# Expert layers of a mixture of experts: f32 products replaced by split products, weights kept raw in one buffer

## The edit

Every f32 operand of the expert products is split into a high part (rounded to float32r by ScalarE's copy) and a low part (the difference, also float32r), and a product becomes three: high by low, high by high, low by high. The tokens are now the stationary operand in the first layer too, with 512 columns moving (both first-layer matrices side by side), so the first layer's result must be turned before the second layer. VectorE subtracts for `w13`, the tokens and the activations; GpSimd subtracts for `w2`. The second layer of tile q-1 runs behind the first layer of tile q. The raw weights have one buffer with three parts (two halves of `w13`, one `w2`), in space of other tensors (`c.y`, `c.xa`), loaded anew for each tile once its part is split; the `w13` halves are laid out in HBM so that each is one contiguous run of 8 KB per partition. The gain vectors of the combine phase move into `c.xa`, and its scratch tile is allocated there.

```diff
-        w13 = sb("f_w13", [P, RING, 2, KD, DEXP])
-        w2 = sb("f_w2", [P, RING, 2, D])
...
+        flat = c.y[:, :, :].rearrange("p k t -> p (k t)")
+        w13 = flat[:, 0:4 * D].rearrange("p (c n) -> p c n", c=PARTS)
+        w2 = flat[:, 4 * D:6 * D].rearrange("p (f n) -> p f n", f=2)
...
+        w13_hi, w13_lo = sb("f_w13_hi", [P, SLOTS, 2, 512]), sb("f_w13_lo", [P, SLOTS, 2, 512])
+        w2_hi, w2_lo = sb("f_w2_hi", [P, 2, 2, D]), sb("f_w2_lo", [P, 2, 2, D])
...
         @block.sync
         def _(sp):
             for q in range(SLOT_TILES):
-                i, b = divmod(q, RING)
                 e = sp.value_load(c.owner[0:1, q:q + 1], min_val=0, max_val=NEXP - 1)
-                wait_reuse(sp, ab_ready[b], i)
-                sp.dma_start(w13[:, b], io["w13"][bass.ds(e, 1)].rearrange("o p w k f -> p (o w) k f")).then_inc(w13_in[b], 16)
-                wait_reuse(sp, o_ready[b], i)
-                sp.dma_start(w2[:, b], io["w2"][bass.ds(e, 1)].rearrange("o p k n -> p (o k) n")).then_inc(w2_in[b], 16)
+                for half in range(2):
+                    wait_reuse(sp, w13_split, max(0, PARTS * (q - 1) + 2 * half + 2))
+                    sp.dma_start(w13[:, 2 * half:2 * half + 2].rearrange("p c n -> p (c n)"),
+                                 io["w13"][bass.ds(e, 1), half].rearrange("o p n -> p (o n)")).then_inc(w13_in[half], 16)
+                wait_reuse(sp, w2_split, 2 * q)
+                sp.dma_start(w2[:, :, :].rearrange("p f n -> p (f n)"),
+                             io["w2"][bass.ds(e, 1)].rearrange("o p k n -> p (o k n)")).then_inc(w2_in, 16)
 
         @block.gpsimd
         def _(pool):
+            def gather(q):
+                wait_reuse(pool, x_turned, max(0, 2 * (q - 1)))
+                pool.indirect_dma_start(xg[:, q % 2], None, c.h2, bass.IndirectOffsetOnAxis(ap=c.rows_of[:, q:q + 1], axis=0)).then_inc(x_in[q % 2], 16)
+
+            def low_w2(q):
+                for f in range(2):
+                    pool.wait_ge(w2_hi_set, 2 * q + f + 1)
+                    pool.tensor_tensor(rounded(w2_lo[:, q % 2, f]), w2[:, f], w2_hi[:, q % 2, f], ALU.subtract).then_inc(w2_split, 1)
+            gather(0)
+            gather(1)
             for q in range(SLOT_TILES):
...
+                if 2 <= q + 1 <= LAST:
+                    gather(q + 1)
+                low_w2(q)
...
         @block.tensor
...
+            def first(q):
+                wait_reuse(pe, prod_set, max(0, q - 1))
+                for part in range(PARTS):
+                    slot = (PARTS * q + part) % SLOTS
+                    if part % 2 == 0:
+                        pe.wait_ge(xt_split, 2 * q + part // 2 + 1)
+                    pe.wait_ge(w13_split, PARTS * q + part + 1)
+                    for kk in range(2):
+                        k = 2 * part + kk
+                        for n, (xt, wt) in enumerate(((xt_hi, w13_lo), (xt_hi, w13_hi), (xt_lo, w13_hi))):
+                            mm = pe.matmul(pab[:, q % 2].rearrange("p w f -> p (w f)"), rounded(xt[:, k // 4, k % 4]), rounded(wt[:, slot, kk]),
+                                           start=(k == 0 and n == 0), stop=(k == KD - 1 and n == 2))
+                    mm.then_inc(part_used, 1)
+
+            def second(q):
+                pe.wait_ge(ht_split, q + 1)
+                wait_reuse(pe, out_act, q)
+                wait_reuse(pe, out_dve, q)
+                for f in range(2):
+                    pe.wait_ge(w2_split, 2 * q + f + 1)
+                    for n, (ht, wt) in enumerate(((ht_hi, w2_lo), (ht_hi, w2_hi), (ht_lo, w2_hi))):
+                        for half in range(2):
+                            mm = pe.matmul(po[:, half], rounded(ht[:, f]), rounded(wt[:, q % 2, f, 512 * half:512 * half + 512]),
+                                           start=(f == 0 and n == 0), stop=(f == 1 and n == 2))
+                mm.then_inc(o_ready, 1)
+            turn_x(0)
+            for q in range(SLOT_TILES + 1):
+                if q <= LAST:
+                    first(q)
+                if q >= 1:
+                    turn_h(q - 1)
+                if q + 1 <= LAST:
+                    turn_x(q + 1)
+                if q >= 1:
+                    second(q - 1)
 
         @block.scalar
         def _(act):
...
+            def high_w13(q, part):
+                n = PARTS * q + part
+                if part % 2 == 0:
+                    act.wait_ge(w13_in[part // 2], 16 * q + 16)
+                wait_reuse(act, part_used, max(0, n - SLOTS + 1))
+                act.activation(rounded(w13_hi[:, n % SLOTS].rearrange("p k n -> p (k n)")), w13[:, part], ACT.Copy).then_inc(w13_hi_set, 1)
+
+            def high_w2(q, f):
+                if f == 0:
+                    act.wait_ge(w2_in, 16 * q + 16)
+                    wait_reuse(act, o_ready, max(0, q - 1))
+                act.activation(rounded(w2_hi[:, q % 2, f]), w2[:, f], ACT.Copy).then_inc(w2_hi_set, 1)
...
+            high_x(0)
+            for part in range(PARTS):
+                high_w13(0, part)
+            for q in range(SLOT_TILES + 2):
+                if 2 <= q:
+                    evict(q - 2)
+                for part in range(PARTS):
+                    if q + 1 <= LAST:
+                        high_w13(q + 1, part)
+                    if part == 0 and q >= 2:
+                        store(q - 2)
+                if q <= LAST:
+                    high_w2(q, 0)
+                if 1 <= q <= SLOT_TILES:
+                    high_h(q - 1)
+                if q + 1 <= LAST:
+                    high_x(q + 1)
+                if q <= LAST:
+                    silu(q)
+                    high_w2(q, 1)
...
         @block.vector
         def _(dve):
...
+            def low_w13(q, part):
+                n = PARTS * q + part
+                dve.wait_ge(w13_hi_set, n + 1)
+                dve.tensor_tensor(rounded(w13_lo[:, n % SLOTS].rearrange("p k n -> p (k n)")), w13[:, part],
+                                  w13_hi[:, n % SLOTS].rearrange("p k n -> p (k n)"), ALU.subtract).then_inc(w13_split, 1)
...
-    o["w13"] = w13.reshape(NEXP, 2, KD, P, DEXP).transpose(0, 3, 1, 2, 4)
+    o["w13"] = w13.reshape(NEXP, 2, 2, KD // 2, P, DEXP).transpose(0, 2, 4, 3, 1, 5).reshape(NEXP, 2, P, 4 * D // 2)
```

More of the change, by code:

```diff
@@ L2706, in phase_f_experts @@
     nc, io = c.nc, c.io
-    RING = 2
+    PARTS, SLOTS = 4, 6
+    LAST = SLOT_TILES - 1
     with ExitStack() as ctx:
@@ L2711, in phase_f_experts @@
         sem = semaphores(nc, ctx, "f_")
-        w13 = sb("f_w13", [P, RING, 2, KD, DEXP])
-        w2 = sb("f_w2", [P, RING, 2, D])
-        xg, xt, out = sb("f_xg", [P, RING, D]), sb("f_xt", [P, RING, KD, P]), sb("f_out", [P, RING, D])
-        act_t = sb("f_act", [P, RING, 2, P])
+        flat = c.y[:, :, :].rearrange("p k t -> p (k t)")
+        w13 = flat[:, 0:4 * D].rearrange("p (c n) -> p c n", c=PARTS)
+        w2 = flat[:, 4 * D:6 * D].rearrange("p (f n) -> p f n", f=2)
+        xg = flat[:, 6 * D:8 * D].rearrange("p (b n) -> p b n", b=2)
@@ new lines, in phase_f_experts @@
+        out = flat[:, 8 * D:10 * D].rearrange("p (b n) -> p b n", b=2)
+        h = c.xa[:, :, :].rearrange("p a t -> p (a t)")[:, 3 * D:3 * D + 2 * DEXP].rearrange("p (b n) -> p b n", b=2)
+        w13_hi, w13_lo = sb("f_w13_hi", [P, SLOTS, 2, 512]), sb("f_w13_lo", [P, SLOTS, 2, 512])
+        w2_hi, w2_lo = sb("f_w2_hi", [P, 2, 2, D]), sb("f_w2_lo", [P, 2, 2, D])
+        xt_hi, xt_lo = sb("f_xt_hi", [P, 2, 4, P]), sb("f_xt_lo", [P, 2, 4, P])
+        ht_hi, ht_lo = sb("f_ht_hi", [P, 2, P]), sb("f_ht_lo", [P, 2, P])
@@ L2716, in phase_f_experts @@
         pt = ctx.enter_context(nc.psum_tensor("f_pt", [P, 2, 4, P], F32))
-        pab = ctx.enter_context(nc.psum_tensor("f_pab", [P, RING, 2, 512], F32))
+        ph = ctx.enter_context(nc.psum_tensor("f_ph", [P, 2, P], F32))
+        pab = ctx.enter_context(nc.psum_tensor("f_pab", [P, 2, 2, DEXP], F32))
         po = ctx.enter_context(nc.psum_tensor("f_po", [P, 2, 512], F32))
-        w13_in, w2_in, x_in = ([sem(f"{n}{i}") for i in range(RING)] for n in ("w13_in", "w2_in", "x_in"))
-        turned, ab_ready, o_ready = ([sem(f"{n}{i}") for i in range(RING)] for n in ("turned", "ab_ready", "o_ready"))
@@ L2721, in phase_f_experts @@
-        xt_set, silu_set, prod_set, out_act, out_dve, out_stored = ([sem(f"{n}{i}") for i in range(RING)] for n in (
-            "xt_set", "silu_set", "prod_set", "out_act", "out_dve", "out_stored"))
-        block = ctx.enter_context(nc.Block())
[L2724 to L2736, removed]
+        w13_in, x_in, out_stored = ([sem(f"{n}{i}") for i in range(2)] for n in ("w13_in", "x_in", "out_stored"))
@@ new lines, in phase_f_experts @@
+        w2_in, w13_hi_set, w13_split, w2_hi_set, w2_split = (sem(n) for n in ("w2_in", "w13_hi_set", "w13_split", "w2_hi_set", "w2_split"))
+        x_turned, xt_hi_set, xt_split, part_used, ab_ready = (sem(n) for n in ("x_turned", "xt_hi_set", "xt_split", "part_used", "ab_ready"))
```

(97 more changed lines are left out.)

## The program it belongs to

```python
def hier_moe(h, p):
    Bn, T, D = h.shape
    t = h.reshape(Bn * T, D)
    ...
    combine = jnp.sum(jax.nn.one_hot(expert_id, N_EXPERTS, dtype=jnp.float32) * top_w[..., None], axis=1)
    a = jnp.einsum('nd,edf->nef', t, p['moe_w1'])
    b = jnp.einsum('nd,edf->nef', t, p['moe_w3'])
    act = jax.nn.silu(a) * b * combine[..., None].astype(t.dtype)
    return jnp.einsum('nef,efd->nd', act, p['moe_w2']).reshape(Bn, T, D)
```

## Baseline

| | |
|---|---|
| time, median of 3 runs | 2314.49 us (2310.81 to 2320.63) |
| the profiled execution's own time | 2318.17 us |
| its span | 2316.3 us |
| PE busy | 2015.3 us (87%) |
| DVE busy | 991.6 us (43%) |
| ACT busy | 687.4 us (30%) |
| POOL busy | 441.6 us (19%) |
| mean granted clock of TensorE | 0.922 |

### Its profile

The page is one execution under the profiler, slowest core; times in us unless marked ns, Lnnn a source line. Parts: engine busy times, 40 slices in busy tenths (PEclk is TensorE's granted clock), DMA queues, the critical chain, the costliest instruction groups (busy, mean ns, idle before and its releaser), DMA issues. The chain is left out here.

```text
span 2316.3 us, 56847 instructions
## 1 busy us (share of the span) xinstructions
PE 2015.3 (87%) x24353; PEld 1729.3 (75%) x24353; DVE 991.6 (43%) x2237; ACT 687.4 (30%) x1626; POOL 441.6 (19%) x557
## 2 busy tenths in 40 slices
PE   5999999987839993998989989779898499999986
PEld 2888888857726772998879979768787488888862
DVE  3565555245773325555546545453543300000006
ACT  4101111245645533433424424220222011111113
POOL 0000000007420004444435522113000000000003
PEclk9999999998868985999989989879998699999998
DMA  6233333204114325111111100035321599999967
GB/s 256 91 110 107 118 118 118 100 22 173 65 50 169 138 96 153 47 36 58 36 46 42 41 15 4 19 115 191 121 85 57 197 354 356 354 356 356 358 231 272
DMA packets 114182, 326.00 MB, mean 141 GB/s; under 512 B 18768, under 2 KB 65456, under 8 KB 102704
## 3 DMA queue, kind: packets, MB, share of 16 engines
q1 hardware_dynamic: 81488, 245.83, 29.9%
q0 software_dynamic: 10800, 41.95, 5.0%
q10 hardware_dynamic: 21680, 35.13, 4.4%
HBM read 256.43 MB, written 66.44 MB: 139 GB/s over the span
## 5 line engine op out<-in xcount | busy, mean ns | idle before, releaser
L2778 PEld LDWEIGHTS f_pab<-f_xt,f_w 128*128 128x128 f32 x2240 | 257.2, 193 | 17.4 <-issue 17.4
L2778 PE MATMUL f_pab<-f_xt,f_w 128*128 128x128 f32 x2240 | 257.5, 276 | 0.8 <-ACT f_xt L2808 0.8
L340 PE MATMUL b_ps<-b_h_hi,b_w_lo 128*128 128x512 f32 (+1 forms) x672 | 239.7, 357 | 8.5 <-DVE b_h_lo L414 8.4
L340 PE MATMUL b_ps<-b_h_lo,b_w_hi 128*128 128x512 f32 (+1 forms) x672 | 238.9, 355 | 0.0
L340 PE MATMUL b_ps<-b_h_hi,b_w_hi 128*128 128x512 f32 (+1 forms) x672 | 238.4, 355 | 0.0
L340 PEld LDWEIGHTS b_ps<-b_h_hi,b_w_lo 128*128 128x128 f32 x672 | 128.0, 190 | 26.4 <-issue 8.6
L2034 DVE TENSOR_TENSOR q_zz<-d_two_i,q_pn 128x128 f32<-128x128 f32 x400 | 100.4, 284 | 108.3 <-PE q_pn L1887 107.2
L340 PEld LDWEIGHTS b_ps<-b_h_hi,b_w_hi 128*128 128x128 f32 x672 | 127.9, 190 | 17.7
L340 PEld LDWEIGHTS b_ps<-b_h_lo,b_w_hi 128*128 128x128 f32 x672 | 128.1, 191 | 17.3
L2793 PE MATMUL f_po<-f_w,f_act 128*128 128x512 f32 x280 | 129.0, 603 | 3.8 <-issue 1.0
L2832 DVE TENSOR_TENSOR f_act<-f_act,f_pab 128x256 f32<-128x256 f32 x35 | 14.8, 421 | 256.7 <-ACT f_act L2813 256.7
(11 more groups left out here) (483 smaller groups left out, 4642.5 us busy)
## 6 DMA issues: line engine op xcount, KB each, us to landing
f_w<-in_w SPq DMA_DIRECT2D x35, 2048.0 KB, 9.8
f_w<-in_w SPq DMA_DIRECT2D x35, 1024.0 KB, 10.0
ys_scratch<-f_out ACTq DMA_DIRECT2D x35, 512.0 KB, 9.0
b_wmod<-in_w_mod ACTq DMA_DIRECT2D x16, 1024.0 KB, 7.0
w_first<-in_w_in SPq DMA_DIRECT2D x14, 1024.0 KB, 4.8
sig_scratch<-b_stage POOLq DMA_DIRECT2D x20, 640.0 KB, 3.6
c_bc<-row_scratch SPq DMA_DIRECT2D x20, 512.0 KB, 4.0
su_scratch<-d_stage SPq DMA_DIRECT2D x16, 640.0 KB, 3.0
```

The source lines that it names most:

```text
L340: mm = pe.matmul(ps[j % 2][:, n, 0:width], rounded(wt[:, j // 2, k, (j % 2) * P:(j % 2 + 1) * P]), rounded(ht[:, k, first:first + width]), ...
L2778: mm = pe.matmul(pab[:, b, w, f * P:(f + 1) * P], w13[:, b, w, k, f * P:(f + 1) * P], xt[:, b, k], start=(k == 0), stop=(k == KD - 1))
```

## Measured

The edit cost 11.4% of the run time.

The changed kernel took 2581.82 us in the median of 4 runs (2576.96 to 2586.85), the kernel before 2317.56 us (2310.81 to 2323.11) beside it. The ratio is 1.1142, with a 95% interval of 1.1102 to 1.1182: 264 us slower where 321 were forecast, and inside the stated range. The profiled execution took 2583.82 us, its span is 2581.7 us, and TensorE's mean granted clock fell from 0.922 to 0.872.

A forecast was written before the change was run, and what follows sets the result against it. A serial loop bounds the expert stage: loads 11.5, ScalarE 6.0, GpSimd 2.9, hand-offs 0.5, 20.9 us a tile. With 34 turns plus 25 us, 736 us replace 413, so 2314 + 323 gives about 2635 us, range 2525 to 2725.

The forecast's parts named there:

- That the w2 load waits for the split of the tile before, and w13 stands behind it in the queue.: Expert stage, SyncE's in-order loads: loading, splitting and loading again become one serial loop, 20.9 us a tile.
- The loads' term: Expert stage, each tile's loads: 8.5 us for weights, about 2.0 start-up, about 1.0 gather and store; 11.5 us.
- ScalarE's term: Expert stage, ScalarE between loads and GpSimd: two w13 parts, two w2 parts, two x copies, h and silu; 6.0 us.
- GpSimd's last subtraction: Expert stage, end of each tile's loop: GpSimd's subtraction of 1024 w2 columns, 4 x 0.724 = 2.9 us.
- Hand-offs: Expert stage, serial loop: passing work between its units, about 0.5 us a tile.
- That TensorE is not the limit: Expert stage, TensorE: 36 one-pass products a tile at 0.355 us, about 13 us, below the loop's 20.9 us.
- Filling and draining: Expert stage, its start and end: 25 us on top of 34 turns of the serial loop.
- That cheaper products alone could save little: Expert stage before the change: TensorE's f32 products and the loads limit it together; no size given for the saving.
- the two limits: Expert stage before the change: 11.8 us a tile for DMA traffic at 356 GB/s, 11.0 us for TensorE's f32 products.

## Review

### Why the prediction was right

**The main cause.** The changed kernel is 264 us slower because loading, splitting and loading again run one after the other for every slot tile: 33 turns of 19.72 us, where the kernel before took 11.79 us a tile with its loads running beside its products. The proof is that changes of order or buffer alone, with the same work and bytes, gave it back: issuing the next tile's w13 loads ahead of the w2 load took the kernel from 2582 to 2408 us, a second raw w2 buffer to 2403 us, and splitting w2 before the next w13 on ScalarE to 2463 us. The second buffer together with the gather of the token rows one tile earlier gave 2310 us, the kernel before's time.

**What was forecast, step by step.**

- *That the w2 load waits for the split of the tile before, and w13 stands behind it in the queue.* Right: the next w2 load left 0.18 us after GpSimd's subtraction ended, w13 1.10 us after that, on the mean of 33 turns.
- *The loads' term, 11.5 us a tile.* It measured 11.53 on the mean, in part by luck. The forecast had 8.5 us of weight bytes at 371 GB/s, 2.0 of start-up and 1.0 for the gather and the store. The start-up held in the turn that was followed through the trace: its first 2 us moved at most 217 GB/s, and 1.1 us of them are SyncE's pause before w13, where its program reads the next owner. But gather and store bring 1.05 MB, which are 2.8 us at 371 GB/s; that the engines then moved 405 GB/s on the mean of the next ten us made up for it. The bytes' price did not stand a test either: with a w2 load cut to an eighth this term fell by 1.28 us, not by the 2.5 of the missing bytes, and why only half of them shows stays open.
- *ScalarE's term, 6.0 us.* It measured 5.42, but it is not quite on the path. The forecast had GpSimd's last subtraction begin when ScalarE's last part is done. GpSimd's two subtractions run back to back, 4.99 us, from the end of ScalarE's first w2 part, and the second began 0.24 us after ScalarE's last part had ended. ScalarE's copies of x and h and the silu stand that little beside the path; the sum is the same.
- *GpSimd's last subtraction, 2.9 us.* Four times the row of 128x256 was too much: the last one took 2.37 us, and 2.60 lie between ScalarE's end and its own. Doing it twice cost 85 us, 2.5 us a turn, so it is in full on the path. The Trainium skill (GPSIMD Engine Reference, Performance versus the Vector engine) gives 4497 ns for 2048 f32 elements; half of it, 2249 ns as an estimate, is a little below the 2365 ns of this trace.
- *Hand-offs, 0.5 us.* They measured 0.18. Together 19.7 us a tile, not 20.9.
- *That TensorE is not the limit.* Right: with 12 instead of 36 products a tile the kernel took 2570 us.
- *Filling and draining, 25 us.* Undersized: 32.9 us from the first gather to the start of the first turn and 21.2 from the last w2 load to the combine phase's first gather, 54 in all. But the stage before had about 20 us of its own beyond 35 tiles of 11.8 (433.0 us between the same two gathers, not 413). The forecast counted filling and draining for the changed kernel only, so part of the error cancels.

**The difference** between the forecast's increase of 323 us and that of the two profiled spans, 265.4, is 57.6 us, and it adds up: the stage after took 705 us (32.9 + 33 x 19.72 + 21.2) instead of 736, 31 us less; the stage before 433 instead of 413, 20 more; and the stage began 6.7 us earlier in the span (1817.14 against 1823.87).

**That cheaper products alone could save little.** Right, because the two limits lie close together: the f32 products take 11.79 us a tile, and a tile took that also where the loads of the last three tiles were left out and the DMA share was 0.23; where the loads set the pace, with the loops cut, it took 11.45. With the loops cut (two w2 buffers, and the gather one tile earlier) the kernel took 2310 us, a ratio of 0.9986 (0.9961 to 1.0011) to the kernel before, at a DMA share of 0.98. Only when loads of an owner that is already there were left out as well did it beat it: 2272 us, a ratio of 0.9825 (0.9800 to 0.9851).

**What the forecast did not see** are the loops behind the first. With the w2 buffer alone 14.6 us a tile remained, since the gather stands behind GpSimd's subtraction; the earlier gather alone gave nothing (2589 us), behind the second buffer 93 us. With w2 split ahead of the next w13 on ScalarE, and nothing else changed, 16.1 us remained, in a loop through VectorE's subtractions, the second layer and the eviction; there, leaving out repeated loads gave nothing (2459 us).

### What to carry to other kernels

Before a buffer is made single, follow one refill around: what must end before the load may leave, what stands in front of it in the queue that issues it, and what the engine that frees it does first. If the circle closes, a tile costs the sum of the legs however idle each engine is, and the price can be read from rows for each leg. When one loop is cut, look for the next loop as well as for the next full unit: a fix that is worth nothing alone may be worth 90 us behind another.

### What the runs showed of the hardware

- VectorE and GpSimd held each other up where both subtracted with two f32 operands in SBUF. VectorE's subtraction of 1024 columns took 1.21 to 1.23 us when none of GpSimd's was under way at its start, and 3.39 us when it began early in one of GpSimd's; it ended 1.1 us after that one. GpSimd's took 3.36 us instead of 2.41 when it began during one of VectorE's. VectorE's subtraction of 512 columns with one operand in PSUM took 0.68 to 0.69 us throughout the changed kernel, also beside GpSimd's. With GpSimd filling with zeros in place of subtracting all of VectorE's were back at 1.21 to 1.23 us; but the fill was over before VectorE began, so how a GpSimd that only writes would do beside it is not shown. The Trainium skill (SBUF — State Buffer, Who interferes with whom) says that a VectorE instruction with two SBUF inputs contends with a GpSimd instruction that reads SBUF, not with one that only writes it; these rows agree with the first half, and no run here shows the second.
- A load whose condition is false on the chip takes almost no time of its queue: of 35 issues of one line, all but the first with a condition, the median is recorded at 0.073 us, the longest at 0.333, the length of an issue without a condition. In the fastest kernel SyncE's queue moved 67 MB in the stage where the same kernel without conditions moved 110.
- In bursts after a pause the loads reached 400 GB/s and more in single slices of 0.5 us, and 405 on the mean of ten us, above the 356 GB/s that the kernel before held steadily and the 365 at a DMA share of 0.98 with both loops cut.
